# Double norm between two blocks: Newton rounds in PSUM, squares shared with VectorE, tiles turned over four banks

**Profiler page.** The page is one execution under the profiler, slowest core; times in us unless marked ns, Lnnn a source line. Parts: engine busy times, 40 slices in busy tenths (PEclk is TensorE's granted clock), DMA queues, the critical chain, the costliest instruction groups (busy, mean ns, idle before and its releaser), DMA issues.

```text
span 860.4 us, 16331 instructions
## 1 busy us (share of the span) xinstructions
PE 834.9 (97%) x6301; PEld 747.9 (87%) x6301; DVE 496.0 (58%) x994; ACT 467.7 (54%) x739; POOL 475.5 (55%) x372
## 2 busy tenths in 40 slices
PE   8999999999999999889999999999999999999995
PEld 7998888999999998679998998999889888888883
DVE  3832434772221327653597725344477699999983
ACT  5434646644544556763557433334455578878763
POOL 5996585989989887677854433256878000000000
PEclk9999999999999999999999999999999999999998
DMA  8664244445555553454632221233545689999931
GB/s 325 212 215 171 98 147 172 158 185 195 199 191 195 179 182 134 147 179 141 215 116 99 100 100 51 100 100 102 190 147 195 246 305 370 353 370 347 391 112 49
DMA packets 24141, 160.98 MB, mean 187 GB/s; under 512 B 3200, under 2 KB 3728, under 8 KB 5392
## 3 DMA queue, kind: packets, MB, share of 16 engines
q1 hardware_dynamic: 21456, 154.67, 49.4%
q10 hardware_dynamic: 2624, 5.44, 1.9%
HBM read 157.62 MB, written 1.05 MB: 184 GB/s over the span
## 4 chain that ended last, share of the span: by engine, by line
PE 87%; DVE 7%; ACT 3%; issue 1%; DMA 1%; POOL 1%; SPq 0%; DVEq 0%; ACTq 0%
PE bank L1161 73%; PE bank L1696 3%; PE bank L1908 1%; PE bank L2025 1%; DMA raw<-weights_dram 1%; DVE work L2486 1%; DVE bank L2546 1%; POOL w_lo L589 1%; PE bank L1259 1%; PE bank L1321 1%; PE bank L1356 1%; PE bank L1307 0%; DVE best L2545 0%; PE bank L1725 0%; ACT w_hi L630 0%
## 5 line engine op out<-in xcount | busy, mean ns | idle before, releaser
L589 POOL TENSOR_TENSOR w_lo<-raw,w_hi 128x512 fp32r<-128x512 f32 x368 | 475.3, 1327 | 187.0 <-ACT w_hi L630 186.8
L1161 PE MATMUL bank<-h_hi,w_hi 128*128 128x256 f32 x864 | 249.9, 289 | 1.9 <-DVE h_lo L2124 1.4
L1161 PE MATMUL bank<-h_lo,w_hi 128*128 128x256 f32 x864 | 244.4, 283 | 0.0
L1161 PE MATMUL bank<-h_hi,w_lo 128*128 128x256 f32 x864 | 244.3, 283 | 0.0
L630 ACT ACTIVATE w_hi<-raw 128x1024 fp32r<-128x1024 f32 x184 | 188.1, 1058 | 84.0 <-PE bank L1161 49.8
L1161 PEld LDWEIGHTS bank<-h_hi,w_hi 128*128 128x128 f32 x864 | 165.4, 191 | 6.3 <-issue 1.7
L1161 PEld LDWEIGHTS bank<-h_lo,w_hi 128*128 128x128 f32 x864 | 165.5, 192 | 0.3
L1161 PEld LDWEIGHTS bank<-h_hi,w_lo 128*128 128x128 f32 x864 | 165.5, 192 | 0.0
L1161 PE MATMUL bank<-w_hi,g_hi 128*128 128x512 f32 x208 | 81.7, 393 | 0.0
L1161 PE MATMUL bank<-w_hi,g_lo 128*128 128x512 f32 x208 | 81.1, 390 | 0.0
L1161 PE MATMUL bank<-w_lo,g_hi 128*128 128x512 f32 x208 | 81.0, 390 | 0.0
(11 more groups left out here) (401 smaller groups left out, 1361.5 us busy)
## 6 DMA issues: line engine op xcount, KB each, us to landing
raw<-weights_dram SPq DMA_DIRECT2D x119, 1024.0 KB, 4.8
spare<-weights_dram SPq DMA_DIRECT2D x18, 1024.0 KB, 6.3
tok<-weights_dram SPq DMA_DIRECT2D x9, 1024.0 KB, 6.5
x_sb<-x_dram SPq DMA_DIRECT2D x2, 512.0 KB, 4.4
work<-final_norm_dram ACTq DMA_DIRECT2D x2, 512.0 KB, 4.8
work<-work ACTq DMA_DIRECT2D x8, 128.0 KB, 4.5
work<-constants_dram ACTq DMA_DIRECT2D x1, 640.0 KB, 5.2
con<-constants_dram ACTq DMA_DIRECT2D x1, 520.0 KB, 3.9
```

Of the source, the lines that this page charges most:

```text
L589: ins = nc.gpsimd.tensor_tensor(w_lo[:, part], raw[:, part], w_hi[:, part].bitcast(F32), ALU.subtract)
L1161: ins = mm(dst, a, b, start=start and n == 0, stop=stop and n == 2, skip_group_check=True)
```

**Timings so far.**

| what | before |
|---|---|
| time, median of 3 runs | 863.76 us (863.66 to 877.26) |
| the profiled execution's own time | 862.2 us |
| its span, first to last instruction | 860.4 us |
| mean granted TensorE clock | 0.996 |
| busy TensorE (PE) | 834.9 us, 97% |
| busy VectorE (DVE) | 496.0 us, 58% |
| busy ScalarE (ACT) | 467.7 us, 54% |
| busy GpSimd (POOL) | 475.5 us, 55% |
| chain that ended last, by engine | PE 87%; DVE 7%; ACT 3%; issue 1%; DMA 1%; POOL 1% |

**Computes.**

```python
# end of the first block
g = jax.nn.sigmoid(rmsnorm(x, ple_norm) @ w_ple_gate)
x = x + (p @ w_ple) * g
x = rmsnorm(x, final_norm)          # x * rsqrt(mean(x*x) + 1e-6) * final_norm
# start of the second block
h = rmsnorm_2(x, norm1_g)           # the same with 1e-6 and norm1_g
parts = split_cols(h @ w_in)
```

**Modification.** The mean squares of the double norm and its Newton round lie in a bank of PSUM instead of `stat`; three of the other norms take a scratch in a bank as well. The square of the second half of the features, after the gain, goes from ScalarE to VectorE. The eight turned pieces of a tile lie two to a bank over four banks instead of four to a bank over two, and rounding and remainder wait for two pieces instead of four. Two weight passes of ScalarE (`hi(first + 6)`, `hi(first + 7)`) move up, tile 1's squares come before the table load of the square root, and four warm matmuls remain of eight. `stat` is 32 columns wider, which puts `work` 128 bytes further up.

```diff
-        stat = sb("stat", 160)
+        stat = sb("stat", 192)
...
         def tile_bank(t, k):
-            return bank[4 + 2 * t + k // 4][:, k % 4 * P:(k % 4 + 1) * P]
+            return bank[4 + k // 2][:, t * S + k % 2 * P:t * S + (k % 2 + 1) * P]
+
+        def double_sums(t):
+            return bank[6 - 2 * t][:, 0:2]
...
# norm_hi_tile (ScalarE); norm_lo_tile (VectorE) likewise, from k // 4 * 4 + 4 to k // 2 * 2 + 2
-                        act_e.wait_ge(sem("norm_turned"), 4 * n + k // 4 * 2 + 2)
+                        act_e.wait_ge(sem("norm_turned"), 4 * n + k // 2 + 1)
...
-            def gained_squares(c, t):
+            def gained_squares(t):
 
-                act_e.wait_ge(sem("gained"), NT * c + t + 1)
-                of = slice(c * 512, (c + 1) * 512)
-                nc.scalar.activation(gain_squares[:, t, of], ple3[:, t, of], ACT.Square, scale=D ** -0.5,
-                                     accum_out=tile_stat[:, t, 2 + c:3 + c]).then_inc(sem("tile_squares"), 1)
+                act_e.wait_ge(sem("gained"), t + 1)
+                nc.scalar.activation(gain_squares[:, t, 0:512], ple3[:, t, 0:512], ACT.Square, scale=D ** -0.5,
+                                     accum_out=tile_stat[:, t, 2:3]).then_inc(sem("tile_squares"), 1)
...
             def plain_squares(c, t):
 
+                act_e.wait_ge(sem("gained"), NT * c + t + 1)
...
-                nc.scalar.activation(tile_stat[:, t, 8:10], tile_stat[:, t, 4:6], ACT.Sqrt).then_inc(sem("tile_rooted"), 1)
+                nc.scalar.activation(tile_stat[:, t, 8:10], double_sums(t), ACT.Sqrt).then_inc(sem("tile_rooted"), 1)
...
             for t in range(NT):
-                gained_squares(0, t)
+                gained_squares(t)
                 plain_squares(0, t)
             ple_tanh(1, 0)
+            hi(first + 6)
             prepare_root()
-            gained_squares(1, 0)
             plain_squares(1, 0)
-            hi(first + 6)
             double_root(0)
+            hi(first + 7)
             prepare_tanh()
             ple_tanh(1, 1)
-            norm_hi_tile(3, "norm1", 0, range(4))
-            hi(first + 7)
-            norm_hi_tile(3, "norm1", 0, range(4, KD))
+            norm_hi_tile(3, "norm1", 0, range(KD))
+            plain_squares(1, 1)
             prepare_root()
-            gained_squares(1, 1)
-            plain_squares(1, 1)
             double_root(1)
...
-            keep_warm(7, 8)
+            keep_warm(7, 4)
...
-            def norm(n=None):
+            def norm(n=None, scratch=None):
 
+                v_ = stat[:, 6:8] if scratch is None else scratch
...
-                rsqrt(stat[:, 4:6], stat[:, 2:4], stat[:, 6:8])
+                rsqrt_in(stat[:, 4:6], stat[:, 2:4], v_)
...
+            def gained_squares(t):
+
+                x = ple3[:, t, 512:D]
+                dve.wait_ge(sem("gained"), NT + t + 1)
+                link(V.tensor_tensor_reduce(gain_squares[:, t, 512:D], x, x, 1.0 / D, 0.0, ALU.mult, ALU.add,
+                                            tile_stat[:, t, 3:4]))
...
             def double_norm(t):
 
-                x = tile_stat[:, t, :]
+                x, v_ = tile_stat[:, t, :], double_sums(t)
+                dve.wait_ge(sem("tile_squares"), t + 1)
+                link(V.tensor_tensor(x[:, 6:7], x[:, 2:3], x[:, 3:4], ALU.add))
                 for c in range(2):
                     dve.wait_ge(sem(f"pair_free{c}"), 22 + t + 1)
-                link(V.scalar_tensor_tensor(x[:, 5:6], x[:, 0:1], RMS_EPS, x[:, 1:2], ALU.add, ALU.add))
-                dve.wait_ge(sem("tile_squares"), NT + t + 1)
-                link(V.tensor_tensor(x[:, 6:7], x[:, 2:3], x[:, 3:4], ALU.add))
-                V.scalar_tensor_tensor(x[:, 4:5], x[:, 5:6], RMS_EPS, x[:, 6:7], ALU.mult, ALU.add)\
+                link(V.scalar_tensor_tensor(v_[:, 1:2], x[:, 0:1], RMS_EPS, x[:, 1:2], ALU.add, ALU.add))
+                V.scalar_tensor_tensor(v_[:, 0:1], v_[:, 1:2], RMS_EPS, x[:, 6:7], ALU.mult, ALU.add)\
                     .then_inc(sem("tile_summed"), 1)
                 dve.wait_ge(sem("tile_rooted"), t + 1)
-                rsqrt(x[:, 10:12], x[:, 8:10], x[:, 4:6])
+                rsqrt_in(x[:, 10:12], x[:, 8:10], v_)
...
             ple_add(1, 0)
+            gained_squares(0)
             double_norm(0)
-            ple_add(1, 1, lambda: norm_lo_tile(3, "norm1", 0, range(4)))
-            norm_lo_tile(3, "norm1", 0, range(4, KD))
+            ple_add(1, 1, lambda i: norm_lo_tile(3, "norm1", 0, range(2 * i, 2 * i + 2)))
+            norm_lo_tile(3, "norm1", 0, range(4, 6))
+            gained_squares(1)
+            norm_lo_tile(3, "norm1", 0, range(6, KD))
             double_norm(1)
```

More of the change, by code:

```diff
@@ L671, in norm_hi_tile @@
                     if t:
-                        act_e.wait_ge(sem("norm_turned"), 4 * n + k // 4 * 2 + 2)
+                        act_e.wait_ge(sem("norm_turned"), 4 * n + k // 2 + 1)
                     else:
-                        act_e.wait_ge(sem("first_turned"), 4 * TILE_NORMS.index(n) + k // 4 * 2 + 2)
+                        act_e.wait_ge(sem("first_turned"), 4 * TILE_NORMS.index(n) + k // 2 + 1)
                     nc.scalar.activation(h_hi[:, k, t * P:(t + 1) * P], tile_bank(t, k), ACT.Copy,
@@ L818, in ple_tanh, with plain_squares @@
                 nc.scalar.activation(gate, gate, ACT.Tanh, scale=stat[:, 26 + t:27 + t]).then_inc(sem("ple_tanh_ready"), 1)
-            def gained_squares(c, t):
+            def gained_squares(t):
+                act_e.wait_ge(sem("gained"), t + 1)
+                nc.scalar.activation(gain_squares[:, t, 0:512], ple3[:, t, 0:512], ACT.Square, scale=D ** -0.5,
+                                     accum_out=tile_stat[:, t, 2:3]).then_inc(sem("tile_squares"), 1)
+            def plain_squares(c, t):
                 act_e.wait_ge(sem("gained"), NT * c + t + 1)
-                of = slice(c * 512, (c + 1) * 512)
-                nc.scalar.activation(gain_squares[:, t, of], ple3[:, t, of], ACT.Square, scale=D ** -0.5,
-                                     accum_out=tile_stat[:, t, 2 + c:3 + c]).then_inc(sem("tile_squares"), 1)
-            def plain_squares(c, t):
                 of = slice(c * 512, (c + 1) * 512)
@@ L2097, in norm @@
                     dve.wait_ge(sem(squares), norm.count)
-                link(V.tensor_scalar(stat[:, 6:8], stat[:, 0:2], RMS_EPS, None, ALU.add))
+                link(V.tensor_scalar(v_, stat[:, 0:2], RMS_EPS, None, ALU.add))
                 dve.wait_ge(sem("norm_rooted"), norm.count)
-                rsqrt(stat[:, 4:6], stat[:, 2:4], stat[:, 6:8])
+                rsqrt_in(stat[:, 4:6], stat[:, 2:4], v_)
                 if n is not None:
@@ L2146, in norm_lo_tile @@
                     if t:
-                        dve.wait_ge(sem("h_hi_done"), KD * n + k // 4 * 4 + 4)
+                        dve.wait_ge(sem("h_hi_done"), KD * n + k // 2 * 2 + 2)
                     else:
-                        dve.wait_ge(sem("first_h_hi"), KD * TILE_NORMS.index(n) + k // 4 * 4 + 4)
+                        dve.wait_ge(sem("first_h_hi"), KD * TILE_NORMS.index(n) + k // 2 * 2 + 2)
                     V.scalar_tensor_tensor(h_lo[:, k, of], tile_bank(t, k), v(gain, k), h_hi[:, k, of].bitcast(F32),
@@ L2297, in _ @@
             dve.wait_ge(sem("pair_free0"), 10)
-            norm()
+            norm(scratch=bank[5][:, 0:2])
             widen_root()
@@ L2370, in _, with ple_add @@
             dve.wait_ge(sem("x_summed"), 4)
-            norm()
+            norm(scratch=bank[6][:, 0:2])
             V.tensor_scalar(stat[:, 26:28], stat[:, 4:6], 0.5, None, ALU.mult).then_inc(sem("roots_halved"), 1)
-            def ple_add(c, t, between=lambda: None):
+            def ple_add(c, t, between=lambda i: None):
                 of = slice(c * 512, (c + 1) * 512)
@@ L2378, in ple_add @@
                 link(V.scalar_tensor_tensor(gate, gate, 1.0, ple3[:, t, of], ALU.add, ALU.mult))
-                between()
+                between(0)
                 link(V.scalar_tensor_tensor(gate, gate, 0.5, x3[:, t, of], ALU.mult, ALU.add))
+                between(1)
                 V.tensor_tensor(ple3[:, t, of], gate, norm_row[:, of], ALU.mult).then_inc(sem("gained"), 1)
+            def gained_squares(t):
[3 more added lines that the diff above has]
+                                            tile_stat[:, t, 3:4]))
             def double_norm(t):
-                x = tile_stat[:, t, :]
+                x, v_ = tile_stat[:, t, :], double_sums(t)
+                dve.wait_ge(sem("tile_squares"), t + 1)
+                link(V.tensor_tensor(x[:, 6:7], x[:, 2:3], x[:, 3:4], ALU.add))
                 for c in range(2):
                     dve.wait_ge(sem(f"pair_free{c}"), 22 + t + 1)
-                link(V.scalar_tensor_tensor(x[:, 5:6], x[:, 0:1], RMS_EPS, x[:, 1:2], ALU.add, ALU.add))
-                dve.wait_ge(sem("tile_squares"), NT + t + 1)
```

(8 more changed lines are left out.)

**After the run.** The edit hardly moved the run time (-0.41%).

| what | before | after |
|---|---|---|
| time, median of 8 runs each | 863.14 us | 859.38 us (857.96 to 860.38) |
| ratio, 95% interval | | 0.9959 (0.995 to 0.9969) |
| the profiled execution's own time | 862.2 us | 857.96 us |
| its span | 860.4 us | 856.2 us |
| busy PE, DVE, ACT, POOL | 834.9, 496.0, 467.7, 475.5 us | 832.1, 489.9, 466.4, 475.2 us |

What follows compares the result with a forecast made beforehand. The prediction took TensorE to be bounded, around 350 to 370 us, by the double norm between the two blocks. It summed 1.9 + 0.1 + 1.0 = 3.0 us and predicted 860.8 us, range 859.0 to 862.8 us.

Steps and rivals of the forecast that it cites:

- the new place of the work region: The work region's move, which the prediction counted as nothing.
- The seam: forecast 3.0 us: Double norm between the two blocks, around 350 to 370 us: 1.9 + 0.1 + 1.0 = 3.0 us saved.
- Tile 0's Newton round shortens by 1.9 us because it lies in PSUM: Tile 0's double norm: two VectorE operations of 1.04 and 1.19 us under GpSimd's work cost about 0.32 us together in PSUM.
- VectorE's share of the squares nets 0.1 us for tile 0: Double norm: one square less on ScalarE per tile, but GpSimd may hold VectorE's square and sum; 0.1 us net, tile 0.
- its strongest way to the other side: Tile 0's square and sum under GpSimd's 2.50 us take back 1.9 us, tile 1's later square costs 0.7 us more; 864.5 us.
- Tile 1's own norm: Double norm of tile 1: nothing goes in its Newton round, where the operation already takes 0.16 us with GpSimd idle.
- Turning in pairs takes 1.0 us off tile 1's wait, and little off tile 0's: Rounding starts after two turned tiles instead of four: about 1.0 us off tile 1's 1.44 us wait, little for tile 0.
- The other norms give nothing: Norms other than the double norm: they wait on nothing that the change removes.

**Why the prediction was right on the time and wrong on two of its terms.**

The time came out 3.5 us shorter (0.9959, interval 0.995 to 0.9969), from 863.14 to 859.38 us, inside the range of 859.0 to 862.8 us and on the forecast side. It has two main causes of like size: the shorter chain of the double norm at the seam between the two blocks, which gave 2.3 us, and the new place of the work region, which gave 1.9 us between the two traces and which the forecast had counted as nothing. The traces, both at full clock through the seam, differ by these 4.2 us; the medians show 0.7 us less. That the result came so near the forecast 3.0 us is therefore in part luck: 0.7 us less at the seam than forecast, 1.9 us that were not forecast, and 0.7 us that the medians lose make 3.5 us.

**The main cause that was missed: the place of the work region.** The forecast counted the move of 128 bytes as nothing. With this move alone the kernel took 861.16 us against 862.77 us (ratio 0.9977, 0.9966 to 0.9987); with all of the change but the move it took 860.42 us (0.9973). In the expert stage, products of the rounded gathered tokens (`slot_hi`, which lie in `work`) with the remainders of the weights came 232.5 ns apart before and 227.9 ns after, while products of `g` with the same weights kept 227 ns. Over all 432 products of gathered tokens with weights this makes 1.8 us, and the traces show the lead growing by 1.9 us over that stage. It is not the region's own address: with `work` left in place and the weights, `h` and `g` moved by 640 bytes, the pace was 227.9 ns too and the time 861.28 us (0.9985, 0.9976 to 0.9994). Before, `work` lay 128 bytes off the weights in units of 256 bytes; after, they lie alike. Why TensorE is slowed by that is not shown by the runs.

**The seam: forecast 3.0 us, measured 2.3 us.** In the traces the first product of tile 1 moved from 370.05 to 367.78 us; all of the change but the move of 128 bytes gave 2.3 us in time as well. Step by step the traces give 1.9 - 0.7 - 0.2 us in tile 0 and 0.5 + 0.7 us in tile 1.

- *Tile 0's Newton round shortens by 1.9 us because it lies in PSUM.* From the reciprocal's start to the scaling's it went from 2.69 us (354.98 to 357.67) to 0.80 us (355.69 to 356.49): the size was right, but in the new order PSUM is not what gave it. With the scratch back in SBUF and all else of the change kept, each operation still took 0.16 us and the time was 859.43 us against 859.38 us. In the new order GpSimd, under whose work the two operations had taken 1.04 and 1.19 us, is idle from 355.04 to 356.69 us, since ScalarE's weight pass now comes earlier. PSUM alone, in the old order, does what the forecast said of it, 0.17 us an operation with GpSimd at work and 0.80 us for the round, but was worth only 1.1 us in time (ratio 0.9987, 0.9977 to 0.9997): the scaling behind it rose from 0.75 to 1.00 us and the warm products, matmuls on constants that only fill the wait, ended too late. The two remedies cure the same wait and do not add.
- *VectorE's share of the squares nets 0.1 us for tile 0.* This step failed. The wait did not go, it moved: the square took 1.33 us under GpSimd's work against 0.68 us in tile 1, the sum behind it 1.11 us against 0.15 us, 1.6 us together. ScalarE's square root was done at 355.66 us instead of 354.95 us, so the term is a loss of 0.7 us. The forecast had named this wait, as its strongest way to the other side, and put it far too low in its sum.
- *Tile 1's own norm, which the forecast did not count, gives 0.5 us.* With GpSimd idle, it took 3.28 us from the end of the addition with the gain to the scaling (361.90 to 365.18) instead of 3.83 us (362.88 to 366.71), and the wait of 0.66 us before tile 1's turning is gone. Whether VectorE's square or the squares' new place ahead of the table load did it, no run separates.
- *Turning in pairs takes 1.0 us off tile 1's wait, and little off tile 0's.* From the start of turning to the first product tile 1 went from 2.54 us (367.51 to 370.05) to 1.80 us (365.98 to 367.78), 0.7 us. Tile 0 went from 2.66 to 2.86 us, held by ScalarE's weight pass, table load and tanh, as forecast.
- *The other norms give nothing.* Both traces reach the seam within 0.1 us of each other, and the lead does not grow at the one norm behind it (2.4 us on either side, about 635 us).

The Trainium skill, "SBUF — State Buffer", section "SBUF: two separate sides", states that GpSimd and VectorE share a port pair by an exclusive lock held for a whole instruction, and that a VectorE operation with two inputs in SBUF needs it against a GpSimd operation that reads SBUF. The traces agree: 1.11 us for a sum of 128 x 1 values under GpSimd's work, 0.15 us with GpSimd idle.

**What the change gives back: four warm products fewer.** The forecast did not price them. With eight again the kernel took 858.04 us, 1.3 us less than the changed kernel's median, and five of its six runs lie within 0.4 us of each other. With four, the seam leaves TensorE 1.30 us and 1.76 us without a product. In one trace of a kernel with the same four the granted clock fell from 1.00 to 0.72 over the 6 us that follow, part of it at 1.2 GHz, and the products ended 1.6 us later; in another it fell to 0.54 over 6 us at the same place. With eight the trace shows 1.00 throughout, and tile 0's products start no later. The profiled execution of the changed kernel kept its clock too and was the shortest of eight, 857.96 us. That the clock fell at this very place in its other runs is argued from their lower mean clock and from these traces; only the shortest was profiled.

Eight warm products alone do not keep the clock. With eight and the old order of work it fell to 0.72 over 6 us where tile 0's products start (only the work region moved) and to 0.78 over 6 us behind waits of 0.69 us and 1.44 us on either side of tile 1's turning (only the scratch moved to PSUM), and seven of the eight runs of the kernel before, with eight warm products as well, spread from 862.00 to 863.76 us. In the new order the first wait at tile 1 is gone and the second is 0.71 us. So the kernel before probably loses time to the clock in some runs too; how much of the difference between the medians is the clock's, the runs do not say.

**What to carry to other kernels.**

When a small operation of VectorE takes 1.0 to 1.2 us instead of 0.16 us, look at what GpSimd does at that time; then either give the operation an operand in a bank or move GpSimd's work, and follow what lands in its place, since here the two operations' 1.9 us over their usual time came back as 1.6 us in the square and the sum. A shift of an allocation is a change to price: compare the distance from start to start of products that read different regions, and try stationary and moving operands alike in units of 256 bytes, which was the faster place here. Warm products look like waste in the timeline; compare the runs' spread and mean clock with and without them before taking them away.

**What the runs showed of the hardware.**

- In the expert stage, a product of 128 x 128 by 128 x 512 in rounded float32 was followed by the next after 227 to 229 ns when its two operands lay alike in units of 256 bytes and after 232 to 233 ns when one lay 128 bytes off. Moving either one was enough.
- With GpSimd at work a scaling from SBUF to SBUF of 128 x 1024 took 1.00 us instead of 0.75 us, a square with its sum of 128 x 512 took 1.33 us instead of 0.68 us, and operations with an operand in a bank kept their time (0.17 us on two numbers).
- Behind two waits of 1.30 us and 1.76 us, with 1.1 us of turning between them, TensorE's granted clock fell to 1.2 GHz for part of the next 6 us in one execution and stayed at 2.4 GHz in another, of two kernels that differ in the scratch's place alone.
